# A hybrid decoder block on eight cores: the first token tiles as a pipeline, eight convolution groups on half 0, residual loads two units behind stores, the last scaling split

## The chip, the cores and the metric

The kernel runs on the 8 cores of one Trainium2 chip. Each core handles 1024 of the 8192 tokens with a full copy of the weights, and the cores exchange nothing. The metric is the device time in microseconds of the slowest core.

## The reference

```python
def reference(x, ...):                                     # x: (4, 2048, 4096) float32
    h = x
    xn = rmsnorm(h, mix_norm_g)
    proj = jnp.einsum('bsd,de->bse', xn, w_in)             # 4096 -> 10240
    b_gate, c_gate, h_in, u, v = jnp.split(proj, split_points, axis=-1)   # five of 2048
    y_a = short_conv_mixer(b_gate, c_gate, h_in, conv_w)   # b * causal_dwconv3(c * h_in)
    y_b = chunked_spatial_gating(gelu(u), gelu(v), spatial_w, spatial_b)  # chunks of 128
    y = concat([rmsnorm(y_a, conv_out_norm_g), rmsnorm(y_b, gmlp_out_norm_g)])
    h = h + jnp.einsum('bse,ed->bsd', y, w_out)            # 4096 -> 4096
    xn = rmsnorm(h, mlp_norm_g)
    a = jnp.square(jax.nn.relu(jnp.einsum('bsd,df->bsf', xn, w_up)))      # 4096 -> 16384
    h = h + jnp.einsum('bsf,fd->bsd', a, w_down)           # 16384 -> 4096
    return rmsnorm(h, final_norm_g)
```

## The kernel before

The program is written out by hand, engine by engine. A helper class keeps one list of instructions per engine and puts a wait in front of an instruction when a buffer that it reads or writes is still in use. So each engine, and each queue of DMA issues (SP for the sync engine, ACT for ScalarE, POOL for GpSimd), works strictly in the order in which the code names things, and an instruction that waits holds up all that stands behind it on its engine.

The 1024 tokens of a core are eight tiles of 128, in two halves of four tiles. Weights come as pieces of 1 MB in bfloat16 (2 MB in float32 in main memory, cast by the DMA), issued by POOL into six slots; `wissue(k)` issues k further pieces, each as soon as its slot is free. The stages:

- *Start.* SP loads two halo rows (`hst`, the two tokens ahead of the core's own), the norm's gain (`grow`) and the first four tiles of x; ACT's queue loads small parameters and the spatial weights `sp_w`. TensorE spreads the gain row over 128 partitions by multiplying with ones (L368), ScalarE copies the result (L370). For each tile `x_norm` squares it on ScalarE (L350, four pieces), makes the inverse root, and VectorE scales it into a bfloat16 tile `xn` (L394); `x_turn` transposes it on TensorE (L406), 8 transposes per bank, and VectorE and ScalarE copy the banks into X (L415, L413). Four tiles are done in this way before the first projection. `spatial_weights` masks `sp_w` on GpSimd (L428), casts it on VectorE (L432) and transposes it (L439).
- *Convolution.* Groups j of 128 channels, three projections each (`conv_c`, `conv_h`, `conv_b`, L464), 32 matmuls of 512 tokens per projection. `conv_seq` says for which half: groups 0 to 3 first on half 0, then the same groups with their weights loaded again on half 1, then groups 4 to 15 on both halves per piece. Behind each of the first eight projections stands one step for tiles 4 to 7 (list `pro`).
- *gMLP* (L590 for v, L464 for u, L573 for the gate).
- *Output projection* (L673), for 8 column blocks `dc`, each in two halves of the contraction (`half` 0 and 1) over 8 tiles t. A unit is one tile: 16 matmuls, then VectorE adds the scaled result to the residual `un[t]` (L680). In half 1 the sum is also multiplied by the next gain (L685), squared, stored to `h_d` by SP (L692), and behind that store SP loads the residual of the next block into the same `un[t]` (L641). The transposes of the sum (L653) come one unit later.
- *MLP up* (L733) and *down* (L785). The down projection adds into `acc` in X (L790), in two column halves `ch`. The sums of the first half are parked in `f_d`.
- *End.* In the last pass each tile gets its last two groups, then `finish(t)`: inverse root (L801 to L805), scaling with the final gain of the parked columns (L809) and of those in `acc` (L814), 2048 columns each on VectorE, and two stores by SP (L812, L817).

## Time and profile before

| | us |
|---|---|
| median of 3 runs (lowest to highest) | 5608.6 (5326.97 to 5707.79) |
| profiled execution, run time | 5346.38 |
| its span on the slowest core (core 2) | 5344.8 |
| spans of all cores | 5287.1 to 5344.8 |

The span is the time from the first to the last instruction of a core; the run time is that of the slowest core with what lies around it. The profile is that of core 2. Three runs of the same kernel lie far apart; comparisons are made with undisturbed runs, of which the profiled one is one.

### The profile page before, as it was taken

Reading aid. Unit: us, or ns where it says so; the run is one execution under the profiler, and the core shown is the slowest. Engines: PE = TensorE matmul, PEld = TensorE weight load, DVE = VectorE, ACT = ScalarE, POOL = GpSimd, SP = SyncE. Lnnn points to the kernel's source line nnn. Section 1 sums busy time; section 2 is a strip of 40 time slices with the busy share of each in tenths; the row PEclk is TensorE's granted clock in tenths of the full one; section 3 lists DMA queues with packets and bytes.
Section 4 is the critical chain, followed back from the end, with each engine's and each line's share of the span. In section 5 each row is a group of like instructions: output and inputs, shape, how many; then the busy total and the mean of one; then the engine's idle time right before and its main releaser. Section 6 shows DMA issues by size and latency. Waiting matters only on the chain.

```text
span 5344.8 us, 60874 instructions; the slowest of 8 cores (5287.1 to 5344.8 us)
## 1 busy us (share of the span) xinstructions
PE 5194.0 (97%) x24818; PEld 2393.0 (45%) x25315; DVE 1021.4 (19%) x1453; ACT 455.5 (9%) x873; POOL 207.5 (4%) x386
## 2 busy tenths in 40 slices
PE   4999999999899999999999999999999999999998
PEld 2444444444444444444444444444444444444443
DVE  3221111112333200100110010012222222222224
ACT  3100001111010000000000000000000010000001
POOL 0000000000000000000000000000000000000000
PEclk8799999999999999999999999999999999999999
DMA  7764444445656544444444455465545477554456
GB/s 184 125 103 71 74 76 74 78 69 104 144 139 140 109 98 96 92 98 95 93 99 93 95 120 133 96 163 111 109 110 131 109 158 189 117 130 104 108 118 213
DMA packets 146679, 610.16 MB, mean 114 GB/s; under 512 B 12052, under 2 KB 14180, under 8 KB 93540
## 3 DMA queue, kind: packets, MB, share of 16 engines
q0 software_dynamic: 54720, 398.48, 42.2%
q1 hardware_dynamic: 90888, 204.56, 11.4%
q8 instruction: 208, 3.41, 0.3%
q10 hardware_dynamic: 800, 3.19, 0.2%
q14 instruction: 63, 0.52, 0.0%
HBM read 929.14 MB, written 75.50 MB: 188 GB/s over the span
## 4 chain that ended last, share of the span: by engine, by line
PE 92%; DMA 4%; DVE 1%; issue 1%; ACT 1%; SPq 0%; DVEq 0%; ACTq 0%
PE ps L733 33%; PE ps L785 33%; PE ps L464 17%; PE ps L673 5%; PE ps L590 4%; DMA h_d<-TMP 3%; DMA TMP<-x 1%; ACT TMP L350 1%; DVE TMP L394 1%; PE ps L406 0%; PE ps L474 0%; PE ps L368 0%; PE ps L653 0%; DVE X L814 0%; SPq L641 0%
## 5 line engine op out<-in xcount | busy, mean ns | idle before, releaser
L733 PE MATMUL ps<-X,WS 128*128 128x512 bf16 x8028 | 1764.6, 379 | 8.8
L785 PE MATMUL ps<-WS,Y 128*128 128x512 bf16 x8028 | 1759.6, 379 | 8.6
L733 PEld LDWEIGHTS ps<-X,WS 128*128 128x128 bf16 x8192 | 800.4, 98 | 972.6
L785 PEld LDWEIGHTS ps<-WS,Y 128*128 128x128 bf16 x8192 | 801.6, 98 | 966.5
L464 PE MATMUL ps<-X,WS 128*128 128x512 bf16 x3995 | 913.7, 387 | 6.8 <-issue 0.8
L790 DVE SCALAR_TENSOR_TENSOR X<-ps,inv,X 128x512 f32<-128x512 f32 x512 | 383.1, 750 | 1345.8 <-PE ps L785 1325.2
L464 PEld LDWEIGHTS ps<-X,WS 128*128 128x128 bf16 x4096 | 402.8, 99 | 491.9 <-issue 82.4
L739 DVE TENSOR_TENSOR TMP<-TMP 128x512 bf16<-128x512 f32 x256 | 177.2, 692 | 1596.3 <-ACT TMP L737 1596.3
L673 PE MATMUL ps<-WS,Y 128*128 128x512 bf16 x2002 | 456.4, 383 | 2.4
L673 PEld LDWEIGHTS ps<-WS,Y 128*128 128x128 bf16 x2048 | 199.7, 99 | 232.2 <-issue 9.4
L737 ACT ACTIVATE TMP<-ps 128x512 f32<-128x512 f32 x256 | 152.8, 597 | 1621.8 <-PE ps L733 1621.8
L590 PE MATMUL ps<-WS,X 128*128 128x512 bf16 x1002 | 220.7, 379 | 1.2
L796 ACT ACTIVATE ps<-X 128x512 f32<-128x512 f32 x64 | 38.5, 602 | 1726.4 <-DVE X L790 1726.4
L590 PEld LDWEIGHTS ps<-WS,X 128*128 128x128 bf16 x1024 | 100.2, 98 | 120.6
L266 POOL DMA_DIRECT2D WS<-w_up x128 | 67.5, 528 | 1723.6 <-PE ps L733 1612.1
L680 DVE SCALAR_TENSOR_TENSOR TMP<-ps,inv,TMP 128x512 f32<-128x512 f32 x128 | 95.2, 746 | 201.4 <-PE ps L673 115.7
L266 POOL DMA_DIRECT2D WS<-w_down x128 | 67.5, 531 | 1701.4 <-PE ps L785 1618.6
L266 POOL DMA_DIRECT2D WS<-w_in x92 | 48.8, 533 | 1171.1 <-PE ps L464 670.0
L492 DVE TENSOR_TENSOR TMP<-ps,TMP 128x512 f32<-128x512 f32 x32 | 22.1, 692 | 353.9 <-PE ps L464 353.9
L406 PE MATMUL ps<-ident_b,TMP 128*128 128x128 bf16 x256 | 25.7, 291 | 52.7 <-DVE TMP L394 52.7
L689 ACT ACTIVATE ps<-TMP 128x512 f32<-128x512 f32 x64 | 38.5, 602 | 440.4 <-DVE TMP L680 407.6
L578 DVE TENSOR_TENSOR TMP<-ps,biasr 128x512 f32<-128x512 f32 x32 | 22.0, 686 | 237.4 <-PE ps L573 237.4
(89 smaller groups left out, 786.8 us busy)
## 6 DMA issues: line engine op xcount, KB each, us to landing
WS<-w_up POOLq DMA_DIRECT2D x128, 1024.0 KB, 8.4
WS<-w_down POOLq DMA_DIRECT2D x128, 1024.0 KB, 12.7
WS<-w_in POOLq DMA_DIRECT2D x92, 1024.0 KB, 10.3
Y<-a_d SPq DMA_DIRECT2D x16, 4096.0 KB, 25.2
WS<-w_out POOLq DMA_DIRECT2D x32, 1024.0 KB, 14.0
a_d<-TMP SPq DMA_DIRECT2D x128, 256.0 KB, 7.6
TMP<-x SPq DMA_DIRECT2D x64, 256.0 KB, 3.6
h_d<-TMP SPq DMA_DIRECT2D x64, 256.0 KB, 3.9
```

What stands on the lines that cost most here:

```text
L266: P.dma("pool", s_w[s], lambda e, src=src, dst=dst: e.dma_start(out=dst, in_=src), writes=[B_w[s]])
L350: P.op("act", lambda e, k=k: e.activation(out=junk[0:n, :], in_=src[0:n, k * 1024:(k + 1) * 1024], func=AF.Square, accum_out=stx[0:n, t * ...
L394: P.op("dve", lambda e: e.scalar_tensor_tensor(out=xn, in0=src, scalar=inv[:, t:t + 1], in1=gbc, op0=ALU.mult, op1=ALU.mult), reads=[bsrc, ...
L464: fns.append(lambda e, kc=kc, b=b: e.matmul(b[:], lhsT=wv[:, kc * 128:(kc + 1) * 128], rhs=xtok(half, kc, 0, H), start=(kc == 0), stop=(kc ...
L590: fns.append(lambda e, kc=kc, b=b, wv=wv, t=t: e.matmul(b[:], lhsT=xtok(t // 4, kc, (t % 4) * 128, 128), rhs=wv[:, (kc % 8) * 512:(kc % 8 ...
L673: fns.append(lambda e, cc=cc, b=b, wv=wv, t=t, half=half: e.matmul(b[:], lhsT=yT[:, half * 16 + cc, t * 128:(t + 1) * 128], rhs=wv[:, (cc ...
L680: P.op("dve", lambda e, b=b, t=t, ic=ic: e.scalar_tensor_tensor(out=un[t], in0=b[:], scalar=inv[:, ic:ic + 1], in1=un[t], op0=ALU.mult, op ...
L733: fns.append(lambda e, kc=kc, b=b, half=half, wv=wv: e.matmul(b[:], lhsT=wv[:, kc * 128:(kc + 1) * 128], rhs=xtok(half, kc, 0, H), start=( ...
L737: P.op("act", lambda e, b=b, half=half: e.activation(out=rl[half], in_=b[:], func=AF.Relu), reads=[bb], writes=[B_rl[half]])
L739: P.op("dve", lambda e, half=half, s=s: e.tensor_tensor(out=ast[s][:, half * H:(half + 1) * H], in0=rl[half], in1=rl[half], op=ALU.mult), ...
L785: fns.append(lambda e, cc=cc, b=b, wv=wv: e.matmul(b[:], lhsT=blk[:, cc, t * 128:(t + 1) * 128], rhs=wv[:, (cc % 8) * 512:(cc % 8 + 1) * 512],
L790: P.op("dve", lambda e: e.scalar_tensor_tensor(out=dst, in0=b[:], scalar=inv[:, 32 + t:33 + t], in1=dst, op0=ALU.mult, op1=ALU.add), reads ...
```

## The change

- At the start ScalarE squares tile t+1 before the copies of tile t, scaled tiles alternate between two buffers (`xn[0]` in TMP, `xn[1]` over the float32 spatial weights in Y), the gain copies alternate between ScalarE and VectorE, and the transposes of a tile fill four banks before the copies are named. Halo rows come after the fourth tile. The spatial weights' load is first on ACT's queue, their mask and cast come ahead of the first weight pieces and of the first scaling, and their transposes go to the end.
- `NS = 8`: groups 0 to 7 run on half 0, then on half 1. The steps for tiles 4 to 7 are spread over 21 projections, and the loads of tiles 5 to 7 wait for named projections.
- In the output projection the load of the next residual of tile t-2 follows the store of tile t; those of tiles 5 and 6 follow the store of tile 7, and that of tile 7 comes after the first unit of the next block.
- At the end the gain is multiplied in right after the last sum (not for the last two column groups), ScalarE scales the parked 2048 columns and 1024 columns of `acc`, VectorE the other 1024, and the last of these is stored from ACT's queue.

```diff
-        conv_seq = [(j, 0) for j in range(4)] + [(j, 1) for j in range(4)] + [(j, None) for j in range(4, 16)]
+        conv_seq = [(j, 0) for j in range(NS)] + [(j, 1) for j in range(NS)] + [(j, None) for j in range(NS, 16)]
...
+        gain_rows()
+        stats(0)
+        spatial_weights()
+        P.wait("pool", Tok(s_xs[2].sem, 16))
+        wissue(3)
+        x_norm(0)
+        stats(1)
+        x_turn(0)
+        x_norm(1)
+        stats(2)
+        x_turn(1)
+        params()
+        x_norm(2)
+        stats(3)
+        x_turn(2)
+        x_norm(3)
+        halo_norm()
+        x_turn(3)
+        halo_turn()
+        wissue(3)
+        spatial_turn()
...
-        pro = [lambda: x_norm(4), lambda: x_turn(4), lambda: (xload(6), x_norm(5)), lambda: x_turn(5),
-               lambda: (xload(7), x_norm(6)), lambda: x_turn(6), lambda: x_norm(7), lambda: x_turn(7)]
+        def gated_load(t):
+            P.wait("sp", Tok(P.sems["pe"], P.cnt["pe"]))
+            xload(t)
+
+        pro = {0: lambda: xload(4), 3: lambda: gated_load(5), 5: lambda: stats(4), 6: lambda: x_norm(4),
+               7: lambda: x_turn(4), 8: lambda: (gated_load(6), stats(5)), 9: lambda: x_norm(5),
+               10: lambda: x_turn(5), 12: lambda: gated_load(7), 14: lambda: stats(6), 15: lambda: x_norm(6),
+               16: lambda: x_turn(6), 18: lambda: stats(7), 19: lambda: x_norm(7), 20: lambda: x_turn(7)}
...
                         if dc + 1 < 8:
-                            un_load(dc + 1, t)
+                            for t2 in ([t - 2] if 2 <= t < 7 else [5, 6] if t == 7 else []):
+                                un_load(dc + 1, t2)
                         defer(1, lambda dc=dc, t=t, xi=xi: turn2(dc, t, xi))
+                    if half == 0 and dc > 0 and t == 0:
+                        un_load(dc, 7)
...
+                if ch == 0 or c < 2:
+                    g0 = ch * 2048 + c * 512
+                    P.op("dve", lambda e: e.tensor_tensor(out=dst, in0=dst, in1=gf[:, g0:g0 + 512], op=ALU.mult),
+                         reads=[B_gf], writes=[B_acc[t][c]])
...
-            av = acc[:, t, :]
-            P.op("dve", lambda e: e.scalar_tensor_tensor(out=FS[s], in0=FS[s], scalar=inv[:, col:col + 1],
-                                                         in1=gf[:, 0:2048], op0=ALU.mult, op1=ALU.mult),
-                 reads=[B_if[t], B_gf], writes=[B_fs[s]])
+            P.op("act", lambda e: e.activation(out=FS[s], in_=FS[s], func=AF.Copy, scale=inv[:, col:col + 1]),
+                 reads=[B_if[t]], writes=[B_fs[s]])
             P.dma("sp", s_fs[s], lambda e: e.dma_start(out=out[t * 128:(t + 1) * 128, 0:2048], in_=FS[s]),
                   reads=[B_fs[s]])
+            av = acc[:, t, 1024:2048]
             P.op("dve", lambda e: e.scalar_tensor_tensor(out=av, in0=av, scalar=inv[:, col:col + 1],
...
+            P.dma("act", s_o[t], lambda e: e.dma_start(out=out[t * 128:(t + 1) * 128, 3072:4096], in_=av),
+                  reads=B_acc[t][2:4])
+            au = acc[:, t, 0:1024]
+            P.op("act", lambda e: e.activation(out=au, in_=au, func=AF.Copy, scale=inv[:, col:col + 1]),
+                 reads=[B_if[t]], writes=B_acc[t][0:2])
```

GpSimd (POOL) at the start; `Y<-Y 128x2048` is the mask of the spatial weights, `WS<-w_in` a weight piece, d16 the landing of `sp_w`, d9 that of the third tile. Before:

```order
L339 AFFINE_SELECT ident_f<-ident_f 128x128 [waits c_dve]
L266 DMA WS<-w_in 128x4096 [waits d9]
L266 DMA WS<-w_in 128x4096 x2
L266 DMA WS<-w_in 128x4096 [waits c_dve,c_pe]
L266 DMA WS<-w_in 128x4096 [waits d11,c_act]
L266 DMA WS<-w_in 128x4096
L428 AFFINE_SELECT Y<-Y 128x2048 [waits d16]
```

And in the change:

```order
L341 AFFINE_SELECT ident_f<-ident_f 128x128 [waits c_dve]
L436 AFFINE_SELECT Y<-Y 128x2048 [waits d16]
L267 DMA WS<-w_in 128x4096 [waits d9]
L267 DMA WS<-w_in 128x4096 x2
L267 DMA WS<-w_in 128x4096 [waits c_dve,c_pe]
L267 DMA WS<-w_in 128x4096 [waits d11,c_act]
L267 DMA WS<-w_in 128x4096
```

The mask has moved ahead of all six pieces.

VectorE (DVE) at the start of the change; the cast of the spatial weights is L440, the scaling of a tile L406, its copies L432, the halo rows' scaling L365 (before, the cast stood behind the copies of the fourth tile, and the halo rows' scaling ahead of everything else):

```order
L440 CAST Y<-Y 128x2048 [waits c_pool]
L406 SCALAR_TENSOR_TENSOR TMP<-Y,inv 128x4096 [waits d7,c_dve]
L356 TENSOR_REDUCE inv<-stx 128x1 [waits c_act]
L360 RECIPROCAL inv<-inv 128x1 [waits c_act]
L432 COPY X<-ps 128x8x128 [waits c_pe] x2
L406 SCALAR_TENSOR_TENSOR Y<-Y,inv 128x4096 [waits d8,c_dve]
```

The cast, which waits for GpSimd's mask, has moved ahead of the first tile's scaling, and the inverse root of a tile ahead of the copies of the tile before.

SP's queue in half 1 of a block of the output projection, from the first store on; `h_d<-TMP` is a store, `TMP<-x` a residual load. Before:

```order
L692 DMA h_d<-TMP 128x512 [waits c_dve]
L641 DMA TMP<-x 128x512 [waits c_dve,c_act,d21]
L692 DMA h_d<-TMP 128x512 [waits c_dve]
L641 DMA TMP<-x 128x512 [waits c_dve,c_act,d22]
L692 DMA h_d<-TMP 128x512 [waits c_dve]
```

And in the change:

```order
L734 DMA h_d<-TMP 128x512 [waits c_dve] x3
L683 DMA TMP<-x 128x512 [waits c_act,d21]
L734 DMA h_d<-TMP 128x512 [waits c_dve]
L683 DMA TMP<-x 128x512 [waits c_act,d22]
L734 DMA h_d<-TMP 128x512 [waits c_dve]
```

Each load (d21 is the end of the store from the same buffer) has moved behind two further stores.

## Rows read from the trace of the kernel before

**Rows 1.** The page's first part: busy us of each engine, share, instructions.

```profile
PE 5194.0 (97%) x24818; PEld 2393.0 (45%) x25315; DVE 1021.4 (19%) x1453; ACT 455.5 (9%) x873; POOL 207.5 (4%) x386
```

**Rows 2.** Spans and mean granted clock by core: core 3.

```profile
core 3: 5310.8 us, clock 0.988
```

**Rows 3.** Timeline of core 2's start: start us, us, engine, line, tiles, [idle before <-releaser].

```profile
2.64 0.88 ACTq L334 DMA_DIRECT2D Y<-sp_w  x1
...
33.13 1.72 POOL L266 DMA_DIRECT2D WS<-w_in  x3 [31.16 <-DMA X<-x]
...
41.92 4.48 DVE L394 SCALAR_TENSOR_TENSOR TMP<-Y,inv 128x4096 bf16<-128x4096 f32 x1
42.05 6.23 POOL L428 TENSOR_SCALAR_AFFINE_SELECT Y<-Y 128x2048 f32<-128x2048 f32 x1 [3.51 <-DMA Y<-sp_w]
...
49.49 0.69 DVE L415 COPY X<-ps 128x1024 bf16<-128x1024 bf16 x1 [1.01 <-PE ps L406]
...
56.80 4.49 DVE L394 SCALAR_TENSOR_TENSOR TMP<-Y,inv 128x4096 bf16<-128x4096 f32 x1 [0.17 <-DVE inv L358]
...
95.42 1.22 DVE L432 CAST Y<-Y 128x2048 bf16<-128x2048 f32 x1
...
98.97 7.74 PE L464 MATMUL ps<-X,WS 128*128 128x512 bf16 x31 [0.22 <-issue]
```

**Rows 4.** Groups of instructions by line and form, core 2: xcount | busy us, mean ns.

```profile
L394 DVE SCALAR_TENSOR_TENSOR TMP<-Y,inv 128x4096 bf16<-128x4096 f32 x6 | 26.9, 4484 | 0.8 <-DVE inv L358 0.3
L350 ACT ACTIVATE TMP<-Y 128x1024 bf16<-128x1024 f32 x24 | 25.3, 1056 | 1.6
...
L814 DVE SCALAR_TENSOR_TENSOR X<-X,inv,TMP 128x2048 f32<-128x2048 f32 x8 | 18.8, 2346 | 0.0
...
L413 ACT COPY X<-ps 128x1024 bf16<-128x1024 bf16 x16 | 16.1, 1011 | 51.2 <-PE ps L406 51.2
```

**Rows 5.** TensorE's timeline in the convolution, core 2: transposes of tiles 4, 5, 7.

```profile
118.26 3.32 PE L406 MATMUL ps<-ident_b,TMP 128*128 128x128 bf16 x32 [3.02 <-DVE TMP L394]
...
141.31 3.38 PE L406 MATMUL ps<-ident_b,TMP 128*128 128x128 bf16 x32 [3.45 <-DVE TMP L394]
...
184.65 2.73 PE L406 MATMUL ps<-ident_b,TMP 128*128 128x128 bf16 x32 [1.63 <-DVE TMP L394]
```

**Rows 6.** Stretches of core 2: us, busy PE, PEld, DVE, ACT, POOL; PEclk, DMA share, GB/s.

```profile
145.00:285.00 140.00, 137.06 (x702) 62.18 (x714) 33.19 (x48) 23.57 (x40) 8.03 (x15) 0.80 0.70 124
290.00:320.00 30.00, 29.84 (x138) 13.58 (x139) 7.78 (x13) 3.01 (x5) 2.64 (x5) 1.00 0.89 150
```

**Rows 7.** The same view of core 4, in its half-1 pass.

```profile
205.00:285.00 80.00, 79.61 (x394) 36.63 (x399) 16.99 (x29) 6.72 (x11) 5.86 (x11) 1.00 0.84 150
```

**Rows 8.** Timeline of SP's queue, core 2: a store and the load behind it.

```profile
1351.44 0.46 SPq L692 DMA_DIRECT2D h_d<-TMP  x1
1366.14 0.33 SPq L641 DMA_DIRECT2D TMP<-x  x1
```

**Rows 9.** Waits: engine, line <- waited for: us in total, times, longest.

```profile
DVE TMP L680 <- DMA TMP<-x: 85.7, 16, 13.5
```

**Rows 10.** TensorE's timeline, core 2: first pieces of the output and up projections.

```profile
1287.09 0.59 PE L673 MATMUL ps<-WS,Y 128*128 128x512 bf16 x2
...
1784.48 0.81 PE L733 MATMUL ps<-X,WS 128*128 128x512 bf16 x3
```

**Rows 11.** The same on core 3.

```profile
1286.52 0.81 PE L673 MATMUL ps<-WS,Y 128*128 128x512 bf16 x3
...
1746.94 0.73 PE L733 MATMUL ps<-X,WS 128*128 128x512 bf16 x2
```

**Rows 12.** Timeline of core 2's end: last matmuls, last pair of sums, last store.

```profile
5317.81 8.15 PE L785 MATMUL ps<-WS,Y 128*128 128x512 bf16 x36
...
5332.47 1.41 DVE L790 SCALAR_TENSOR_TENSOR X<-ps,inv,X 128x512 f32<-128x512 f32 x2
...
5340.43 0.33 SPq L817 DMA_DIRECT2D out<-X  x1
```

More of the change, by code:

```diff
@@ L20 @@
 NTT = 8
+NS = 8
 NW = 6
@@ new lines, in gain_rows @@
+        def gain_rows():
+            for k in range(8):
+                b, bb = bank()
+                P.pe([lambda e, b=b, k=k: e.matmul(b[:], lhsT=ones_f[0:1, :], rhs=grow[0:1, k * 512:(k + 1) * 512],
+                                                   start=True, stop=True)], reads=[B_grow, B_const], writes=[bb])
+                if k % 2 == 0:
+                    P.op("act", lambda e, b=b, k=k: e.copy(out=gbc[:, k * 512:(k + 1) * 512], in_=b[:]),
+                         reads=[bb], writes=[B_gbc[k]])
+                else:
+                    P.op("dve", lambda e, b=b, k=k: e.tensor_copy(out=gbc[:, k * 512:(k + 1) * 512], in_=b[:]),
+                         reads=[bb], writes=[B_gbc[k]])
@@ L398, in x_turn @@
         def x_turn(t):
             half, t0 = t // 4, (t % 4) * 128
+            xo, bxo = (xn[t % 2], B_xn[t % 2]) if t < 4 else (xn[0], B_xn[0])
+            banks = [bank() for _ in range(4)]
             for f in range(4):
-                b, bb = bank()
+                b, bb = banks[f]
                 b16 = b[:].bitcast(BF16)
@@ L755, in build_nc @@
         s_o = [newsem() for _ in range(NTT)]
+        s_p = [newsem() for _ in range(NTT)]
         B_stf = [Buf("stf%d" % t) for t in range(NTT)]
```

114 lines of the change are left out of this document (56 added, 58 removed).

## The prediction

> **What bounds the kernel now.** I read the page's busy times first, then the spans of the cores, then each place where TensorE is not fed. TensorE is busy for 5194.0 of 5344.8 us [rows 1], so the change can only win at the edges: the reader should look for the time before the first projection, for holes between matmuls, for stretches at a lower clock, and for what follows the last matmul. The cores differ: core 3 needs 5310.8 us [rows 2], 34 less than core 2, and the run ends with the slowest.
>
> Four edges matter. *Start*: the first projection matmul of core 2 stands at 98.97 us. Scaling of the first token tile starts at 41.92, of the second at 56.80 [rows 3]: the tiles go one behind another, 14.9 us each, since one scratch tile and one order of work let ScalarE's squares of a tile begin only after the copies of the tile before. *Convolution*: TensorE stands still for 3.02, 3.45 and 1.63 us for tiles 4, 5 and 7 [rows 5]. *Output projection*: core 2 runs it from 1287.09 to 1784.48, 497.4 us [rows 10], core 3 from 1286.52 to 1746.94, 460.4 us [rows 11], with equal work. The queue's rows say why: the store at 1351.44 is followed by the load of the same buffer only at 1366.14 [rows 8]; the load must wait for its own store, and all later stores stand behind it. VectorE then waits 85.7 us in 16 pieces for loaded residuals [rows 9]. *End*: the last matmul ends at 5325.96 (5317.81 + 8.15), but VectorE comes to its last pair of sums only at 5332.47 and the last store is issued at 5340.43 [rows 12].
>
> **The change part by part.** *Pipelined start.* A second scratch tile, squares of the next tile ahead of the copies, and gain copies split over two engines shorten the period of a tile; but the change also puts the spatial weights' mask (GpSimd) ahead of the first weight loads, and its cast (VectorE) ahead of the first scaling. So the start now waits for those spatial weights. Before, they were issued at 2.64 and the mask started at 42.05 as they landed [rows 3]; six weight pieces joined the same DMA engines from 33.13 on. Now their load is first in its queue and no weight piece is issued before the mask. No row shows that landing time. Bounds: 31 us, just under the 33.13 at which the third tile has landed, and 42 as now. I take 35, nearer to the lower end, since the competing pieces go. Then: mask 6.2, cast 1.2, scaling 4.5 [rows 3, 4], with hand-overs E = 47.4 for the end of the first scaling. Gain rows and first squares, which were done by 41.92 in the old order, don't bind.
>
> Each further tile costs VectorE 4.5 of scaling, and its second copy ends 3.8 us after the scaling (49.49 + 0.69 - 46.40 [rows 3]): 8.3. ScalarE needs 4 x 1.06 of squares with short read-outs, 2 x 1.0 of copies [rows 4] and a root, about 7. With hand-overs I take 8.9, so the fourth scaling ends at 47.4 + 26.6 = 74. Behind it stand the halo rows' squares (done 2.5 later, an estimate), their scaling (4.5, as many columns as a tile's), the fourth tile's copies (1.5) and the last transposes (1.9): the projections start at 74 + 10.4 = 84.4, **14.6 us earlier**. With the landing at 42 it is 91.4 (7.6 earlier), at 31 it is 80.4 (18.6 earlier).
>
> The skill weighs on this landing. In the rows the spatial weights needed 39.4 us while four 2 MB tiles went [rows 3]. The Trainium skill, DMA: Bandwidth & Descriptors, section Issuing engines are not separate DMA queues, says that DMAs of all issuers interleave on the same engines and that another issuer saves only the time to issue. By that rule alone the load gains its 1.6 us of earlier issue, lands at 40.4, and the sum is 5 us higher. I keep 35, since the pieces that joined at 33.13 are gone too.
>
> The first three weight pieces now leave at about 41.5 instead of 33.13; their cover is the 40 us to the first projection. The other three wait for the halo transposes (82) and are wanted from about 108 on: nothing. Tile loads 5 to 7 are held back on the sync queue until named projections are done; behind them stand only bias loads for the gMLP stage, hundreds of us later.
>
> *Eight groups on half 0.* Twelve more weight pieces are loaded, with no more matmuls. Tiles 4 to 7 are squared, scaled and transposed over 21 projections instead of 8, each step one projection ahead of its use; a scaling of 4.5 us fits in a projection of 7 to 8.5 us. Of the 8.1 us of waits [rows 5] I keep 1 for tile 7, whose scaling stands behind a longer row of VectorE work: **-7**. The price is DMA load, 1.05 MB per 7.0 us in two passes of 24. Core 4 shows such a pass at full clock: 150 GB/s at a DMA share of 0.84, TensorE busy 79.61 of 80 us [rows 7]. Nothing lost; bounds 0 and +25 (rival).
>
> *Residual loads two units behind stores.* A load now waits for a store issued two units, 7 us, earlier. A wait of 14.7 us [rows 8] holds the queue for some 7 us once, the next loads find their stores done, and the queue has caught up before the 8 units are over. The last three loads go out near the end of the second half and are wanted 17 us into the next first half, where 13 us latencies still fit. Core 2 gets core 3's 460.4: **-37**; cores 3 and 5 get nothing. Bounds: 0 and -37.
>
> *Last scaling split.* A gain multiplication of about 0.7 us goes beside each of the last sums; VectorE has the time of 16 matmuls, 16 x 8.15/36 = 3.6 us [rows 12], and uses about 2.4 with the wait for the square between: hidden. Per tile in the tail VectorE loses two passes of 2.35 [rows 4] and gets one of half width, 1.2 to 1.3. So it keeps up with TensorE's 7 us per tile, and the backlog of 6.5 us (5332.47 - 5325.96) goes. ScalarE takes 2 x 1.06 and 1.06 instead [rows 4] plus squares and an issue, about 5.5 of 7 us per tile; after the last reciprocal its 3.6 us replace 4.7. **-7.5**; bounds -3 (ScalarE slower per column than in its squares, stores closer together) and -9.
>
> **Sum.** Core 2: 5344.8 - 14.6 - 7 - 37 - 7.5 = 5278.7. Core 3: 5310.8 - 14.6 - 7 - 7.5 = 5281.7. The slowest core is then any of several near 5281; the run adds the 1.6 us between its 5346.38 and the span. Two or three us come back as the half-speed stretches after the three convolution waits go: **5280 us**, 1.2% under the profiled execution. The median shown, 5608.6, is 4.9% above that execution and the lowest run, 5326.97, 0.4% below; the forecast is for an execution like the profiled one, since the three runs shown are spread by disturbance more than by anything in this change.
>
> **The rivals.** *a. The residual queue stays late.* Loads as well as stores take long while weight pieces arrive; if half of core 2's 37 us stays, it ends near 5299. For it: the last loads meet the next pieces. Against: eight banks of slack and core 3.
>
> *b. The half-1 pass runs out of weights.* Six slots are a lead of about 35 us. If all eight cores together get pieces only every 9.5 us (110 GB/s), 24 pieces lose 24 x 2.5 - 35 = 25 us: 5305. Against: core 4's row.
>
> *c. The clock, cheaper.* From 145 to 285 us core 2 was granted 0.80 of full clock, between its levels of 1.2 and 2.4 GHz, and 1.00 after 290 [rows 6], while core 4 had 1.00 [rows 7]. If the new rhythm spares all cores this, 140 x 0.20 = 28 us go: 5252.
>
> *d. The clock, dearer (slower than before).* A denser start on all cores may hold the lower clock for longer. Each further 100 us at 0.80 cost 20, so 66 us of gain are gone after 330 more; from there the change is slower. Held through both mixers, to 1287, it costs 200: 5480. Against: full clock came back under full load in these rows. The Trainium skill, TensorE: Matmul & The Clock Gate, section Seeing it yourself, tells of a peak-current limit that holds a die at 13/16 while dense matmuls last; by that rule all of the rest would run at 0.81 and take about 1150 us more, which the 1.00 after 290 us contradicts.
>
> *e. No earlier start*: the spatial weights land as late as now, 5287; inside the forecast's range.
>
> **How the numbers follow.** Forecast 0.48; e 0.16; a 0.12; b 0.07; c 0.08; d 0.05 (its full length by the rule, 6430, under 0.01 of it); 0.04 for something unnamed. The range takes in the forecast, e, a, b and c, with 0.3% (16 us) by which executions differ: 5245 to 5325. Within 2% is about what a measurement of this kernel can tell from no change. Faster by over 2% of the profiled execution, below 5239, needs c and the early landing together, or the unnamed: 0.09. Slower by over 2%, above 5453, is d in its long form: 0.04. The rest, 0.87, is within 2%.
>
> **What would show it.** Mask start near 35 (32 to 42); first projection matmul near 84; no wait of TensorE over 1.5 us for transposes in the convolution; DMA share up to 0.9 in the half-1 pass with TensorE busy; output projection about 460 us on every core and the waits of VectorE for residuals nearly gone; the end of the span 11 to 13 us after the last matmul. Wrong would be a projection start above 92, holes before the half-1 projections, or a granted clock near 0.8 past 330 us.

## The result, and the profile after

The changed kernel took 5253.29 and 5254.10 us, the kernel before 5326.97, 5330.42 and, in its profile, 5346.38: a ratio of 0.9859 (from two runs each, without 5346.38), 95% interval 0.9817 to 0.9902, so faster, by less than 2%. The medians of four runs each, 5475.01 after and 5469.51 before, hold runs in which the cores of one die or of both had a lower mean clock (0.905 to 0.918 after), which the forecast left aside and which no time below includes unless it is said. The forecast of 5280 is 27 us above 5253; its range, made for a run like the profiled one although two of the three runs shown had taken 5608.6 and 5707.79, holds 5253 but not that median.

The busy times, then the spans and clocks of two cores. TensorE has lost 40 us of busy time with the same number of matmuls [rows 1], so it was not only waits that went. The cores now end within 5.4 us of each other; before it was 58 us.

```profile
PE 5154.1 (98%) x24818; PEld 2381.3 (45%) x25315; DVE 1031.0 (20%) x1497; ACT 476.0 (9%) x885; POOL 210.7 (4%) x398
```

```profile
core 2: 5246.5 us, clock 0.998
...
core 6: 5251.7 us, clock 0.996
```

The timeline of core 2's start, the answer to [rows 3]. The mask starts at 31.72 and takes 2.00, not 6.23; the scalings of four tiles (L406) follow at steps of 8.3, 9.3 and 8.3; the halo rows' scaling (L365) is the last; the first projection stands at 75.10, not 98.97.

```profile
31.72 2.00 POOL L436 TENSOR_SCALAR_AFFINE_SELECT Y<-Y 128x2048 f32<-128x2048 f32 x1 [29.77 <-DMA Y<-sp_w]
...
33.83 1.23 DVE L440 CAST Y<-Y 128x2048 bf16<-128x2048 f32 x1 [8.97 <-POOL Y L436]
34.97 4.48 DVE L406 SCALAR_TENSOR_TENSOR TMP<-Y,inv 128x4096 bf16<-128x4096 f32 x1
...
43.25 4.47 DVE L406 SCALAR_TENSOR_TENSOR Y<-Y,inv 128x4096 bf16<-128x4096 f32 x1
...
52.58 4.47 DVE L406 SCALAR_TENSOR_TENSOR TMP<-X,inv,Y 128x4096 bf16<-128x4096 f32 x1
...
60.85 4.48 DVE L406 SCALAR_TENSOR_TENSOR Y<-X,inv,Y 128x4096 bf16<-128x4096 f32 x1
...
67.81 4.47 DVE L365 SCALAR_TENSOR_TENSOR WS<-WS,inv,Y 2x4096 bf16<-2x4096 f32 x1 [0.17 <-DVE inv L360]
...
75.10 1.49 PE L498 MATMUL ps<-X,WS 128*128 128x512 bf16 x3
```

The stretch of core 2 from 130 to 285 us (columns as in [rows 6]): no holes, DMA share 0.92 with TensorE busy for all but 0.4 us, and, unlike [rows 6], the full clock. No core shows 0.81 in this profile.

```profile
130.00:285.00 155.00, 154.61 (x1120) 78.14 (x1119) 51.67 (x72) 33.21 (x59) 10.90 (x20) 1.00 0.92 173
```

TensorE's first pieces of the output and of the up projection on core 2: 1225.56 to 1685.99, 460.4 us (before 497.4 [rows 10]). In the waits of that stretch VectorE's sums wait for TensorE alone; the wait for loaded residuals [rows 9] is gone.

```profile
1225.56 0.81 PE L715 MATMUL ps<-WS,Y 128*128 128x512 bf16 x3
...
1685.99 4.28 PE L778 MATMUL ps<-X,WS 128*128 128x512 bf16 x19
```

```profile
DVE TMP L722 <- PE ps L715: 166.8, 63, 2.8
```

The end of core 6, which ends last. VectorE takes the last sum as soon as TensorE is done (5232.3), and the last store is issued at 5238.12: 5.8 us after the last matmul, where it was 14.5 [rows 12]. But the span ends 13.6 us after that issue, at 5251.7 (11.6 to 15.1 on the eight cores); before it was 4.4 on core 2. The windows show the DMA engines full at 350 GB/s.

```profile
5229.77 2.54 PE L831 MATMUL ps<-WS,Y 128*128 128x512 bf16 x11
...
5232.41 0.75 DVE L836 SCALAR_TENSOR_TENSOR X<-ps,inv,X 128x512 f32<-128x512 f32 x1 [2.41 <-PE ps L831]
...
5238.12 0.33 SPq L871 DMA_DIRECT2D out<-X  x1
```

```profile
5220.00:5230.00 10.00, 9.95 (x48) 4.52 (x47) 5.30 (x9) 6.90 (x11) 0.00 (x0) 1.00 1.01 353
5230.00:5240.00 10.00, 2.31 (x11) 0.87 (x9) 2.36 (x5) 5.72 (x9) 0.00 (x0) 0.77 1.02 349
```

For core 2, from 5344.8 to 5246.5: start -23.9; from the first projection to the output projection 1188.1 to 1150.5, -37.6 (7.7 of waits, about 30 of the stretch at 0.81 and of the pieces at half clock behind the waits); output projection -37.0; up, down and end 3560.3 to 3560.5, nothing.

### The profile page after: what moved, and what is told of

It reads as the page before. It is cut to its first block, busy times and chain, and to the rows that moved or that the text cites. A ratio compares the mean times of both kernels' runs of the same rounds, so it can differ in the third digit from the quotient of the medians.

```text
span 5251.7 us, 60999 instructions; the slowest of 8 cores (5246.3 to 5251.7 us)
## 1 busy us (share of the span) xinstructions
PE 5154.1 (98%) x24818; PEld 2381.3 (45%) x25315; DVE 1031.0 (20%) x1497; ACT 476.0 (9%) x885; POOL 210.7 (4%) x398
## 4 chain that ended last, share of the span: by engine, by line
PE 98%; DMA 1%; issue 1%; DVE 0%; ACT 0%; POOL 0%; ACTq 0%; DVEq 0%; POOLq 0%
PE ps L778 34%; PE ps L831 34%; PE ps L498 17%; PE ps L715 8%; PE ps L632 4%; DMA Y<-sp_w 1%; PE ps L508 0%; PE ps L420 0%; PE ps L695 0%; DVE TMP L406 0%; ACT TMP L352 0%; PE ps L615 0%; DVE WS L365 0%; PE ps L601 0%; POOL Y L436 0%
## 5 line engine op out<-in xcount | busy, mean ns | idle before, releaser
L548 ACT ACTIVATE Y<-TMP,gab 128x512 bf16<-128x512 f32 x32 | 23.1, 722 | 425.5 <-DVE TMP L547 425.5
## 6 DMA issues: line engine op xcount, KB each, us to landing
WS<-w_out POOLq DMA_DIRECT2D x32, 1024.0 KB, 13.6
```

## Experiments

"Before" beside a time are runs of the kernel before on the same chip.

**One part undone.** The first four kernels are the changed one without one of its parts. The residual loads first:

```diff
-                            for t2 in ([t - 2] if 2 <= t < 7 else [5, 6] if t == 7 else []):
-                                un_load(dc + 1, t2)
+                            un_load(dc + 1, t)
...
```

> The changed kernel with the residual loads back behind their own stores; all else as changed. If the order of the queue made the 37 us of core 2 (theory), the output projection is again uneven: 458 us on some cores, 470 to 497 on others, with waits of VectorE for residual loads of 30 to 90 us in the profile and half-clock stretches there; the run ends 12 to 37 us later, 5266 to 5290. Rival: the loss came from the disturbed state of the convolution before it (lower clock, a late start); then the output projection stays at 458 us on all cores and the run at 5253.

5266.19 us, 13 above. The cores are uneven again: output projection 460.4 us on cores 3, 5 and 7, 471 to 476 on the others. On core 2 the queue's and TensorE's rows show one such event: a load held for its own store from 1400.96 to 1419.90, and TensorE still for 13.47 us behind it. The mechanism is as predicted; how often the queue falls behind differs: once on each of the five slower cores here, three times on core 2 before.

```profile
1400.96 0.39 SPq L734 DMA_DIRECT2D h_d<-TMP  x1
1419.90 0.33 SPq L683 DMA_DIRECT2D TMP<-x  x1
```

```profile
1448.18 0.58 PE L695 MATMUL ps<-ident_b,TMP 128*128 128x128 bf16 x4 [13.47 <-DVE TMP L727]
```

The last scaling as before (VectorE scales 2 x 2048 columns per tile, two stores by SP):

```diff
-                if ch == 0 or c < 2:
-                    P.op("dve", lambda e: e.tensor_tensor(out=dst, in0=dst, in1=gf[:, g0:g0 + 512], op=ALU.mult), ...)
...
+            P.op("dve", lambda e: e.scalar_tensor_tensor(out=FS[s], in0=FS[s], ..., in1=gf[:, 0:2048], ...))
+            av = acc[:, t, :]
```

> The changed kernel with the old last scaling (both products on VectorE, 2048 columns per store, one queue). After the change the end of the span lies 19.4 us behind the last matmul, as before, though the last store is issued 13 us ahead of the end. Theory: the end is bound by the stores, whose packets are half as long (4096 B) and fill the DMA engines to 1.0 over the last 25 us; then undoing the split gives an end 18.8 to 19.5 us behind the last matmul again, and the run stays within 2 us of 5253. Rival from the prediction: VectorE's backlog was the bound and the split took 7.5 us off it; then the run is about 7 us longer.

5255.44, cores 5246.6 to 5253.9: the split bought nothing that can be told. On core 4 the last matmul ends at 5235.0 and the last store goes out late, at 5249.39, 14.4 us behind it, yet it lands 4.5 us later; with the split it goes out 5.8 behind and lands 14.5 later on that core. From the last matmul to the end it is 18.7 to 19.5 us on the eight cores without the split, 17.4 to 20.9 with it. Two bounds lie on the same end.

```profile
5224.71 10.31 PE L830 MATMUL ps<-WS,Y 128*128 128x512 bf16 x46
...
5241.15 1.40 DVE L835 SCALAR_TENSOR_TENSOR X<-ps,inv,X 128x512 f32<-128x512 f32 x2
...
5249.39 0.33 SPq L862 DMA_DIRECT2D out<-X  x1
```

```profile
core 4: 5253.9 us, clock 0.996
```

Four groups, with the steps for tiles 4 to 7 behind the first eight projections:

```diff
-NS = 8
+NS = 4
...
+        pro = {0: lambda: (stats(4), x_norm(4)), 1: lambda: x_turn(4), 2: lambda: (xload(6), stats(5), x_norm(5)),
+               3: lambda: x_turn(5), 4: lambda: (xload(7), stats(6), x_norm(6)), 5: lambda: x_turn(6),
+               6: lambda: (stats(7), x_norm(7)), 7: lambda: x_turn(7)}
```

> The changed kernel with four groups on half 0 again and the steps for tiles 4 to 7 behind the first eight projections; start, residual loads and split as changed. TensorE should wait some 8 us in the convolution (three holes of 1.6 to 3.6 us). Theory of the clock A (stop and go of TensorE in its first 100 us brings the 0.81 stretch of 130 to 290 us): the stretch comes back on most cores, mean clock 0.985 to 0.99, run 5253 + 8 + 28 = 5289. Theory B (the slow serial start brings it): no stretch, mean clock 0.995 or more, run 5261. Theory C (it comes with an execution, whatever the kernel): the same kernel shows it in some runs and not in others.

5294.22 and 5292.21. The holes are back (3.0, 5.0, 1.3 and 3.4 us), so six cores, at full clock, take 5261 to 5270 us. Cores 6 and 7 take 5287.1 and 5292.7, in both runs the last ones, with a granted clock of 0.81 from 128 us on for 162 us. The first two holes, before 128 us, are the same on all eight cores. Core 7:

```profile
130.00:285.00 155.00, 153.09 (x777) 68.16 (x776) 37.41 (x55) 20.12 (x34) 9.55 (x18) 0.81 0.80 119
```

The old order of the start, all else as changed:

```diff
+        P.wait("pool", Tok(s_xs[2].sem, 16))
+        for t in range(4):
+            stats(t)
+            x_norm(t)
+            x_turn(t)
+            if t == 0:
+                wissue(NW)
...
```

> The old start (halo rows first, tiles one behind another, six pieces after the first tile, spatial weights last), with the eight groups, residual order and split of the change. First projection at 98 to 100 us instead of 75 to 80, so at least 20 us longer: 5275. Clock theory A (stop and go in the projections): no holes in the projections, no stretch at 0.81, 5275. Theory B (slow start): stretch of about 160 us at 0.81 on most cores, mean clock 0.988, 5275 + 29 = 5304. Theory C: clocks differ from run to run, with no relation to the kernel.

5274.96, 5277.13 and 5279.87, and once 5345.66: by the first three the start is worth 21 to 26 us. No core shows 0.81 in the profile (5274.96). In 5345.66 cores 0 to 3 took 5307 to 5344 us at mean clocks of 0.981 to 0.987, the others 5267 to 5275 at 0.994 to 0.996. So the old start does not bring a lowered clock each time, and doesn't rule it out.

**The start and the end by themselves.** The second scaled tile gets a buffer of its own and the mask and cast move back, so that the first scaling waits for nothing but its tile:

```diff
-        xn = [tb16(0, 4096), yb16(0, 4096)]
+        xn = [tb16(0, 4096), tb16(10240, 4096)]
...
-        spatial_weights()
         P.wait("pool", Tok(s_xs[2].sem, 16))
         wissue(3)
+        spatial_weights()
```

> The changed kernel with the second scaled tile in a buffer of its own (not over the spatial weights), the mask behind the first three weight pieces and the cast behind the third tile's scaling, so that the first scaling waits for nothing but its own tile. Theory: the first scaling of the changed kernel stands at 39.58 only for the spatial weights, though its inverse root is there at 23.5; set free it starts near 24 to 28, later tiles follow in steps of 9 or as their x lands, and the first projection stands at 62 to 66 instead of 75 to 80: 12 us earlier, run near 5241. Rival: the DMA engines bind; tiles 3 and 4 of x land at 34 to 45 and the weight pieces behind them later, so the chain starts earlier but waits in the middle and the first projection moves by under 5 us: run 5248 to 5253.

5248.18. On core 2 the first scaling starts at 24.14 and the first projection at 63.99, on six cores at 63.8 to 65.8: 10 to 15 us earlier than on the same cores of the changed kernel. On cores 1 and 5 it stands at 71.4 and 71.8: on core 1 the first scaling starts 5.7 us later (29.82), behind the landing of the first tile, on core 5 the chain stops for a small parameter load (8 KB, landed 48 us in). The mask, beside a scaling again on core 2, takes 5.38 us; on core 5, where it falls between two scalings, 2.00. Core 2, core 5, and core 1, where the mask starts first and the scaling is the one that takes longer:

```profile
24.14 4.48 DVE L406 SCALAR_TENSOR_TENSOR TMP<-Y,inv 128x4096 bf16<-128x4096 f32 x1
...
33.38 5.38 POOL L436 TENSOR_SCALAR_AFFINE_SELECT Y<-Y 128x2048 f32<-128x2048 f32 x1
...
63.99 2.34 PE L501 MATMUL ps<-X,WS 128*128 128x512 bf16 x5
```

```profile
38.92 2.00 POOL L436 TENSOR_SCALAR_AFFINE_SELECT Y<-Y 128x2048 f32<-128x2048 f32 x1 [1.42 <-DMA Y<-sp_w]
...
48.46 0.31 PE L396 MATMUL ps<-ident_f,Y 48*128 48x48 f32 x1 [6.04 <-DMA Y<-gb]
```

```profile
37.65 2.04 POOL L436 TENSOR_SCALAR_AFFINE_SELECT Y<-Y 128x2048 f32<-128x2048 f32 x1
...
38.10 5.88 DVE L406 SCALAR_TENSOR_TENSOR TMP<-Y,inv 128x4096 bf16<-128x4096 f32 x1
```

One store of 2048 columns in place of two of 1024 at the end:

```diff
-            P.dma("act", s_o[t], lambda e: e.dma_start(out=out[t * 128:(t + 1) * 128, 3072:4096], in_=av), ...)
-            P.dma("sp", s_p[t], lambda e: e.dma_start(out=out[t * 128:(t + 1) * 128, 2048:3072], in_=au), ...)
+            P.dma("sp", s_o[t], lambda e: e.dma_start(out=out[t * 128:(t + 1) * 128, 2048:4096], in_=acc[:, t, :]), ...)
```

> The changed kernel with one store of 2048 columns (8192-byte rows) per finished tile in place of two of 1024 columns (4096-byte rows). Theory: at the end the DMA engines are full (share 1.02 to 1.04 at 345 to 360 GB/s over the last 25 us of the changed kernel, against 425 GB/s with the wider rows before), so the wider rows land sooner: the stretch from the last matmul to the end of the span shrinks from 19.0 to 13 to 15 us, and every core's span falls by 4 to 6. Rival: the last tile's two column halves now wait for one another before anything is stored, and the last store of 1 MB has its own latency of some 8 to 9 us: the end stays at 18 to 20 us and the span within 1 us of the changed kernel's.

5252.51. The end takes 16.6 to 18.6 us from the last matmul (17.4 to 20.9 in the changed kernel): 1 to 2 us, less than expected, so the width of the rows is the smaller part of it, and the run is 1 us shorter, which one run can't tell from none. Half the bytes:

```diff
-            P.dma("sp", s_fs[s], lambda e: e.dma_start(out=out[t * 128:(t + 1) * 128, 0:2048], in_=FS[s]), ...)
```

> Leaves out the stores of the parked 2048 columns at the end, so half of the output is not written; everything else of the changed kernel stays, also the scaling of these columns. Theory: in the changed kernel the end is bound by the stores of eight cores that end together (share 1.02 at 350 GB/s over the last 22 us, against 404 GB/s and an end of 16 us on a core that ends alone): with half the bytes the stretch from the last matmul to the end shrinks from 17.4 to 20.8 us to 9 to 12, and all spans to about 5238 to 5243. Rival: the chain of the last tile (sums, root, scaling, one store's latency) sets it: 17 to 19 us and spans of 5245 to 5250.

5243.53, 5267.98 and 5268.75. The end takes 8.7 to 8.8 us on all eight cores: what stretched it was the stores. On core 6 the DMA share is 0.40, not 1.02. In the two longer runs one pair of cores (6 and 7, then 2 and 3) took 5263 to 5267 us at a mean clock of 0.991 to 0.994 and the other six 5234 to 5242; more on this below.

```profile
5225.70 2.32 PE L831 MATMUL ps<-WS,Y 128*128 128x512 bf16 x10
```

```profile
core 6: 5236.8 us, clock 0.998
```

```profile
5220.00:5228.00 8.00, 8.00 (x38) 3.43 (x35) 3.02 (x5) 5.15 (x9) 0.00 (x0) 1.00 0.40 162
5228.00:5237.00 9.00, 0.03 (x1) 0.00 (x0) 2.36 (x4) 3.96 (x5) 0.00 (x0) 0.74 0.40 163
```

Freed mask, halo rows right behind the first tile and the wide store together, run twice:

> Freed mask as above, halo rows handled right after the first tile, and the wide store at the end. If both theories hold, the first projection stands near 61 and the end is 4 to 6 us shorter: 5253 - 14 - 5 = 5234. If only the start holds, 5239; if only the end, 5248; if neither, 5253.

> Again the kernel with the freed mask, early halo rows and wide store, whose undisturbed cores took 5231 to 5241 us before. Theory: start and end gains add up to 10 to 18 us on all cores, run near 5240. It also starts its projections earliest, at 63: under theory A (holes) no core shows the 0.81 stretch; two cores of it took 5261 and 5265 us at a mean clock of 0.991 in one run, so if it shows again, holes are not its only cause.

5266.33 in the first, 5244.43 and 5292.48 in the second. Cores without the stretch took 5231 to 5243 us; in 5266.33 cores 4 and 5 took 5260.9 and 5264.8, in 5292.48 cores 0 to 3 took 5258 to 5291.

Last, on top of these three parts, the second column group of the final pass joins the two that are done tile by tile, so that the last four tiles are finished every 10.5 us instead of 7:

```diff
-                for c in range(2 if (last and ch == 1) else 4):
+                for c in range(1 if (last and ch == 1) else 4):
...
+                    for t in range(4):
+                        down_group(wp[0], blk, bblk, t, 1, ch, True)
                     for t in range(NTT):
-                        for c in range(2):
-                            down_group(wp[c], blk, bblk, t, 2 + c, ch, True)
+                        for c in range(1 if t < 4 else 0, 3):
+                            down_group(wp[c], blk, bblk, t, 1 + c, ch, True)
```

> The best kernel so far (freed mask, early halo rows, wide store) with the second column group of the last pass taken into it: tiles 0 to 3 get it ahead, tiles 4 to 7 get three groups of 3.5 us each before they are finished, so the last four tiles come every 10.5 us instead of 7. Theory (the end is bound by the final stores, 2 MB per tile in 7 us on top of the parked loads): the last tile's stores no longer stand behind a backlog, the stretch from the last matmul to the end falls from 16 to 19 us to 11 to 13, and spans from 5232 to 5243 to 5226 to 5238. Rival: the last pieces of weights come too late for the first tiles and TensorE waits as long as is won: no change.

5232.15, 5233.78 and 5234.28: 0.9803 of the kernel before (0.9780 to 0.9827), and 20 us below the changed kernel, for all four parts together (11 of it against the three parts' 5244.43, which was on another chip). The end takes 11.4 to 11.7 us on all cores. On core 4 the last matmul ends at 5220.6, the last store goes out as soon as before, 5.9 us behind it, and lands 5.7 later.

```profile
5204.72 15.92 PE L834 MATMUL ps<-WS,Y 128*128 128x512 bf16 x72
...
5226.51 0.33 SPq L872 DMA_DIRECT2D out<-X  x1
```

```profile
core 4: 5232.2 us, clock 0.996
```

**The stretch at 0.81.** The groups alone, put into the kernel before:

```diff
+NS = 8
-        conv_seq = [(j, 0) for j in range(4)] + [(j, 1) for j in range(4)] + [(j, None) for j in range(4, 16)]
+        conv_seq = [(j, 0) for j in range(NS)] + [(j, 1) for j in range(NS)] + [(j, None) for j in range(NS, 16)]
...
+        pro = {0: lambda: xload(4), 3: lambda: gated_load(5), 5: lambda: stats(4), 6: lambda: x_norm(4), ...}
```

> The kernel before with the eight groups on half 0 and the spread steps for tiles 4 to 7 alone: old start, old residual queue, old end. Theory A (the 0.81 stretch of the granted clock from about 128 us follows the holes of the convolution, where TensorE stops for 3 us and starts again): no hole above 1 us, no core with 0.81, all cores at 1.00 after the start, and each of the cores that had it before wins 28 us beside the 8 us of holes. The slowest core is then one with the late residual queue: near 5344 - 8 - 28 = 5308. Theory B (the order of the start decides it): the start is the old one, so six of eight cores show 0.81 for 140 to 160 us and the run is near 5337. Theory C (it comes and goes by chance from execution to execution): some cores show it, and which ones differs.

5314.57 and 5292.28, before 5327.35 and 5331.18. No hole, no 0.81 on any core; core 2, with three waits of 11 to 14 us for residuals left, takes 5313.0. The next two kernels, made from the changed one, part the two things that this edit does.

> The changed kernel (eight groups, early start, all the rest) in which the squares of tiles 4 to 7 stand in the same step as their scaling again, one projection before the transposes, as in the kernel before, so that TensorE should have four holes of 1.5 to 5 us between 125 and 220 us. Theory A (holes in TensorE's work bring the 0.81 stretch): some cores show 0.81 for about 160 us and are 28 us longer beside the 8 to 14 us of holes; run near 5290, as in the kernel with four groups, which had it on two cores. Rival G (four groups and their two passes close together bring it, with the heavier weight traffic sooner): no stretch, all cores 8 to 14 us longer and no more: near 5264.

```diff
-               5: lambda: stats(4), 6: lambda: x_norm(4), ...
+               6: lambda: (stats(4), x_norm(4)), ...
...
```

In its profile (5443.37) cores 0, 1, 6 and 7 were at 0.81 from 75 to 80 us on for about 1080 us, so only cores 2 to 5 tell: holes of 3.1 us (on core 2 at 135, 165 and 216 us), and no 0.81 behind them up to 4480 us. In its other runs the cores that kept the full clock took 5259 to 5271 us, some 16 longer than in the changed kernel, with no 28 on top. Theory A, by which any stop of TensorE brings the stretch, falls.

> The changed kernel with four groups on half 0 as before, but the steps for tiles 4 to 7 spread over eleven projections with squares a projection ahead of the scaling and the scaling one ahead of the transposes: four groups without holes. Theory A: no hole above 1.5 us, so no 0.81 stretch and spans as with eight groups, 5247 to 5254. Rival G: the stretch is there on two cores or more, which end near 5280. If the loads of tiles 6 and 7 come too late there is a hole, and the run says nothing on this.

```diff
+        pro = {0: lambda: stats(4), 1: lambda: (x_norm(4), xload(6), stats(5)), 2: lambda: x_turn(4),
+               3: lambda: (x_norm(5), xload(7)), 4: lambda: x_turn(5), 6: lambda: stats(6), 7: lambda: x_norm(6),
+               8: lambda: (x_turn(6), stats(7)), 9: lambda: x_norm(7), 10: lambda: x_turn(7)}
```

5282.43: six cores at 5246 to 5252 without any hole, cores 4 and 5 at 5275.6 and 5280.9. Their stretch starts at 83 us, 8 us behind the first projection, with TensorE busy without a break (core 5; core 4 6 us behind it):

```profile
76.00:82.00 6.00, 6.00 (x25) 2.52 (x24) 1.29 (x3) 0.00 (x0) 0.00 (x0) 0.85 0.96 188
85.00:240.00 155.00, 155.00 (x890) 72.45 (x889) 47.93 (x64) 35.99 (x62) 9.15 (x17) 0.81 0.81 152
```

The profile of best has it too, on cores 6 and 7 from 69.5 to 230 us, 6 us behind a first projection without a stop; here core 7:

```profile
72.00:225.00 153.00, 153.00 (x974) 72.25 (x973) 42.49 (x61) 30.09 (x53) 8.80 (x16) 0.81 0.89 170
```

So with the early start a pair of cores can get the stretch with no stop before it but the start. Under the old start, where the kernel before showed it on most cores in every session so far, two further kernels fill the missing cells: the kernel before with smooth4's steps, and with holes8's.

> The kernel before with its four groups, its old start, residual queue and end, but with the squares, scalings and transposes of tiles 4 to 7 spread over eleven projections: four groups without holes. Under the old start six of eight cores show the 0.81 stretch with four groups and holes, none with eight groups and no holes; this run and the next fill the other two cells. Theory A (the stop and restart in the convolution bring it): no hole above 1.7 us after the first projection and no 0.81 stretch from 128 us on; spans of cores with late residuals near 5308 and of the others near 5272. Rival G (four groups and their heavier early weight traffic bring it): stretch on four to six cores, run near 5335.

> The kernel before with eight groups (old start, residual queue and end), but the squares of tiles 4 to 7 in the same step as their scaling, so that TensorE has holes of 3 us near 160, 190 and 240 us. Theory A: 0.81 for about 160 us on four to six cores, starting some 10 us after a hole; those end 28 us later than without it, run near 5345. Rival G: holes of 3 us and no stretch on any core, as on the four undisturbed cores of the changed kernel with such holes; run near 5322.

On that chip the kernel before took 5330 to 5341 us in eight runs, with 56 of 64 cores at 0.985 to 0.990 of the clock. b_smooth4: 5298.56 to 5302.15 (ratio 0.9930, 0.9910 to 0.9949), no stretch on any core in the profile, and no core under 0.992 in three runs. b_holes8: 5312.64 to 5324.12 in seven runs, no stretch in the profile; in an eighth, 5339.96, cores 6 and 7 stood at 0.986 and 0.985 (ratio of all eight 0.9968, 0.9954 to 0.9982). Core 2 of each:

```profile
130.00:285.00 155.00, 153.69 (x941) 75.23 (x956) 43.13 (x65) 28.36 (x48) 11.24 (x21) 1.00 0.96 163
```

```profile
130.00:285.00 155.00, 143.16 (x1032) 74.52 (x1048) 49.34 (x68) 37.97 (x66) 9.14 (x17) 0.97 0.85 164
```

Under this start neither four groups nor holes from 159 us on bring it by themselves on most cores. The kernel before has both, and its first hole comes 16 us behind the first projection (115 us). Two more kernels on that: eight groups with this one early hole alone, and four groups with all holes but this one.

```diff
+        pro = {0: lambda: (stats(4), x_norm(4)), 1: lambda: x_turn(4), 8: lambda: (gated_load(6), stats(5)), ...}
```

> The kernel before with eight groups, as above without holes, except that tile 4 is squared, scaled and transposed right behind the first two projections as in the kernel before: one hole of 3 us near 115 us, 16 us after the first projection, and no later one. Theory E (it is the stop soon after the start that brings the 0.81 stretch; the stops at 159 us and later did not, on eight of eight cores): 0.81 from 127 to 130 us on for 160 us on four to six cores, run near 5335 to 5345. Rival F (the early stop counts only together with the four groups or with the further stops): no stretch, run 5295 to 5316 as without any hole.

> The kernel before with its four groups and its holes for tiles 5, 6 and 7, but no hole for tile 4 (its squares, scaling and transposes spread over three projections): the first stop comes 30 us or more after the first projection. Theory E: no 0.81 stretch; run 5300 to 5318. Rival F: the stretch on four to six cores, starting some 10 us after the first hole; run near 5335.

> The kernel with the early stop alone again, since on the chip of its first run the kernel before itself ran without the 0.81 stretch (5310 to 5319 us, cores at 0.991 to 0.994 of the clock), so that the two runs there tell nothing on it. Only if the kernel before shows the stretch beside it (cores at 0.985 to 0.989) does it count. Theory E (the stop soon after the start is enough): 0.81 from 127 us on for 160 us on four to six cores, run near 5335. Rival F (it needs four groups or the further stops as well): no stretch, 5295 to 5316.

b_early1 took 5306.89, 5321.29 and 5326.93, b_late3 5313.69, the repeat 5302.24 and 5303.61; no stretch in any of the three profiles. But the kernel before, beside them, took 5310 to 5332 and 5317.57 and 5320.38 us, its cores at 0.990 to 0.996: in these two sessions it had hardly any stretch itself. These runs don't tell the two apart.

## Why the prediction came out as it did

Three steps failed. The clock, whose stretch the sum took to stay, accounts for the 27 us. The other two, the price of the mask at the start (with the landing before it) and the landing of the last stores, miss by -9.3 and +7.5 and nearly cancel. So it is in part luck that 5253 lies next to the 5252 of rival c.

*Residual loads, -37 on core 2: right.* 37.0, to 460.4 on the cores of the profile; undone, the waits come back.

*Convolution waits, -7: right* (7.7: of 8.1, 0.4 is left, at tile 7). *Rival b*: the half-1 pass ran at 173 GB/s with TensorE fed. *Rivals a, d and e* did not come: no wait for residuals, full clock, an earlier start.

*Start, -14.6: right in its mechanism, too small; it came out at -23.9, beyond the bound of 18.6.* The step that failed is "mask 6.2, cast 1.2, scaling 4.5" behind a landing at 35. On core 2 the spatial weights landed at 31.7, the mask took 2.00, and the first scaling ended at 39.45 rather than 47.4; the tiles' period held (8.6, not 8.9). So of the 9.3 us by which the projections came sooner than 84.4, the mask is 4.2 and the landing 3.3. The 6.23 had been read from a mask that ran beside VectorE's scaling [rows 3], and the change takes it away from there; freemask puts it back beside one: 5.38. It was also one core's reading. On core 2 before, the scaling had begun first; on cores 0, 1, 4 and 7 the mask began first, took 2.00, and the scaling took 4.85 to 5.90 in place of 4.48. Core 0 before:

```profile
41.53 2.00 POOL L428 TENSOR_SCALAR_AFFINE_SELECT Y<-Y 128x2048 f32<-128x2048 f32 x1 [2.71 <-DMA Y<-sp_w]
...
42.21 5.60 DVE L394 SCALAR_TENSOR_TENSOR TMP<-Y,inv 128x4096 bf16<-128x4096 f32 x1
```

The ends show that the two take turns: a mask that starts during a scaling ends 1.86 to 1.88 us behind it, however early it started (core 2 before, six cores of freemask), and a scaling that starts during a mask ends 4.28 or 4.29 us behind that (four cores before, core 1 of freemask). The Trainium skill, GPSIMD Engine Reference, section Specifications, says that GpSimd shares its SBUF interface with VectorE and contends with VectorE instructions that have two SBUF inputs, which this scaling has; the durations agree. On core 6 the landing was at 36.3 and the first projection at 80.11, and it is core 6 that ends last. The landing went as I argued from the rows, not at the 40.4 of the prediction's other estimate, which reckoned with the weight pieces still beside it.

*Last scaling split, -7.5: wrong, 0.* Its steps held as far as I had followed them: VectorE keeps up with TensorE, the backlog of 6.5 us is gone, the last store is issued 8.7 us sooner behind the last matmul. The step that failed is the unsaid one, that the landing of the stores stays at 4.4 us. Per tile 2 MB are stored in 7 us, 300 GB/s, and the last parked loads come on top; the queue that had stood on VectorE now stands on the DMA engines. halfout (8.7 us) and end3 (11.4) show it. It may also have got harder because the cores now end together; this was not tested by itself. Core 6, with core 7 still at work, gets 349 to 353 GB/s at a full share; core 2 before, when core 3 had ended at 5310.8 (if the two started together), got 429 from 5315 to 5325; and core 6 of u_residual, whose neighbour ended at 5247.9, got 404, with an end of 15.8 us. Rows of twice the width don't explain the 429: wide has them, too, and core 2 there gets 350 from 5230 to 5240. Core 2 before, core 6 of u_residual:

```profile
5315.00:5325.00 10.00, 9.95 (x47) 4.57 (x47) 8.46 (x8) 1.58 (x5) 0.00 (x0) 1.00 1.02 429
```

```profile
5240.00:5252.00 12.00, 8.78 (x41) 3.80 (x39) 4.66 (x9) 7.34 (x14) 0.00 (x0) 1.00 1.00 404
```

The Trainium skill, HBM Reference, section Specifications (TRN2), states a bandwidth shared by the two cores of a pair, 358 GB/s each, and about 425 for one alone; these rows come near both figures, though other stretches at a full share with both cores at work read up to 390 (u_split, core 4, 5230 to 5240).

*The clock: the step that failed most.* I took the 0.80 stretch [rows 6] to stay as it was and gave rival c, its going, 0.08. It went on all six cores that had it: about 30 us of core 2's 98, more than the whole distance from 5280 to 5253. With c's 28 us taken off, -9.3 on the start and +7.5 at the end, core 2's 5278.7 becomes 5248.9, 2.4 above its 5246.5. Against c I had nothing but that the new rhythm might not matter; core 4, spared in the same run [rows 7], showed that the stretch is no fixture of this code and should have raised its chance well above that.

What brings the stretch is open; what makes it rarer is shown in part. Shown, under the old start: it goes from most cores when the steps for tiles 4 to 7 are spread so that TensorE does not stop (b_smooth4, b_groups), and also when they stop it later with eight groups (b_holes8), so neither four groups nor a stop as such is enough for it. Not shown: whether the hole 16 us behind the first projection is enough, or only together with the others; b_early1 and b_late3 fell where the kernel before itself was spared, and in u_groups six cores with such a hole kept the full clock. And it is not gone for good: beside the one run of u_start, in 5 of 16 runs of kernels with the early start and no holes in the convolution (halfout twice, best, best2, smooth4) one or two pairs of cores took 25 to 55 us longer at a lower mean clock, and such a run took 5266 to 5292. The changed kernel's own two had none; against the kernel before where that runs without it (5310 to 5332) the gain would be some 1.1 to 1.5%, an estimate, since the two were not run side by side there.

## What to carry to other kernels

An operation's duration is that of its surroundings: before moving one, look what ran beside it in the row from which its price is read, and read the same row on other cores. When work ahead of a queue of stores is made faster, count the bytes per unit against what the engines carry when all cores end together; if that is full, spread the last units (end3) rather than speed up the scaling. A clock stretch that some cores of the same run are spared is a term with a chance of its own, and spreading the steps that stop TensorE early is a cheap bid for it: here it brought the cores with a lowered clock from 56 of 64 to 0 of 24 (b_smooth4), though under the early start a pair still had it (smooth4).

## What the runs showed of the hardware

- Between its levels of 1.2 and 2.4 GHz TensorE's granted clock has a state at 0.81 of full speed. In the kernels here it lasted 160 to 162 us, started 6 to 10 us behind the first projection or behind the end of a stop, came on two neighbouring cores (0 and 1, 2 and 3, 4 and 5, 6 and 7) within 1 us, and ended under full load; in holes8's profile it lasted about 1080 us on two such pairs and some 900 on the other two. The Trainium skill, TensorE: Matmul & The Clock Gate, section Seeing it yourself, tells of a limit at 13/16 that takes a whole die and holds while the load lasts: the level agrees; whole die and holding do not, for pairs of a die went apart, and in the changed kernel's profile no core showed it under the same load.
- Whether the same program shows it differs from pair to pair, run to run and session to session.
- A GpSimd mask of 128x2048 float32 takes 2.00 us alone, and one that starts during a VectorE scaling of two inputs ends 1.9 us behind it (6.23 in all on core 2 before); a scaling of 4.48 us that starts during the mask ends 4.3 us behind it (5.90 in all on core 1 before).
- A load of 8 KB issued behind some 9.5 MB of others landed 30 us (core 2 of freemask) to 41 us (core 5) after its issue.
- The last store of 0.5 MB landed 11.6 to 15.1 us behind its issue in the changed kernel, with the engines full (1.02 on core 6), and 4.7 to 4.8 in halfout, at 0.40; a last store of 1 MB took 4.3 to 6.2 before the change and without the split.
